# Probability transposes of the attention moved from TensorE to SyncE's DMA queue

### What does this kernel compute?

```python
def dilated_group_attention(q, k, v, window, dilation):
    ...
    s = jnp.einsum('bdnqhe,bdnkhe->bdnhqk', qb, kk).astype(jnp.float32) * (HEAD_DIM ** -0.5)
    ...
    s = jnp.where(valid[None, None, :, None], s, NEG_INF)
    m = jnp.max(s, axis=-1, keepdims=True)
    p = jnp.exp(s - m)
    l = jnp.sum(p, axis=-1, keepdims=True)
    o = jnp.einsum('bdnhqk,bdnkhe->bdnhqe', p, vv) / l
    ...
ATTN_GROUPS = ((128, 1), (512, 4), (2048, 16))   # window, dilation; 4 heads of 64 each
```

### What was edited?

Blocks 28 to 45 of the first sequence and 8 to 45 of the second have their probabilities turned by a DMA transpose, issued by SyncE in its iteration ix-2, straight from `prob` to `probT`; `pt` and `ptcopy` are left out for them, and whoever waited for these waits for the DMA's semaphore. The transpose always covers all 1024 columns, also where only half of them hold probabilities that are used. The third group's weights, one request of 1536 KB at block 14, become four at blocks 14, 17, 20 and 23.

```diff
@@
+        BY_DMA = ((28, 46), (8, 46))
+
+        def turned_of(q):
+            return sum((hi - lo) // 2 for lo, hi in BY_DMA[:q])
+
+        def by_dma(q, ix):
+            return BY_DMA[q][0] <= ix < BY_DMA[q][1]
+
+        def pts(q, ix):
+            return q * NBLK + ix + 1 - 2 * turned_of(q) - max(0, min(ix + 1, BY_DMA[q][1]) - BY_DMA[q][0])
+
+        def wait_turned(e, q, ix):
+            e.wait_ge(sg[f"fT{ix % 2}_in"], 16 * (turned_of(q) + (ix - BY_DMA[q][0]) // 2 + 1))
@@ pv
-                e.wait_ge(sg["b_ptcopy"], n + 1)
+                if by_dma(q, ix):
+                    wait_turned(e, q, ix)
+                else:
+                    e.wait_ge(sg["b_ptcopy"], pts(q, ix))
@@ pe_b
-                if ix >= 1:
+                if ix >= 1 and not by_dma(q, ix - 1):
                     pt(ix - 1)
@@ softmax
-                if ix >= 2:
-                    e.wait_ge(sg["b_pt"], n - 1)
+                if ix >= 2 and by_dma(q, ix - 2):
+                    wait_turned(e, q, ix - 2)
+                elif ix >= 2:
+                    e.wait_ge(sg["b_pt"], pts(q, ix - 2))
@@ pool_b
-                if ix == 14:
-                    e.wait_ge(sg["b_proj"], N0 + 16)
-                    e.dma_start(out=wqs[0][:], in_=wqkv[2]).then_inc(sg["wg2_in"], 16)
+                if ix in (14, 17, 20, 23):
+                    c = (ix - 14) // 3 * 1536
+                    if c == 0:
+                        e.wait_ge(sg["b_proj"], N0 + 16)
+                    e.dma_start(out=wqs[0][:, c:c + 1536], in_=wqkv[2][:, c:c + 1536]).then_inc(sg["wg2_in"], 16)
@@ sp_b
+            def turn_prob(ix):
+                n = q * NBLK + ix
+                e.wait_ge(sg["b_exp"], 2 * n + 2)
+                e.wait_ge(sg["b_pv"], n - 1)
+                e.dma_start_transpose(out=probT[ix % 2][:].rearrange("p (c t) -> p c t", c=8), in_=prob[ix % 2][:]).then_inc(sg[f"fT{ix % 2}_in"], 16)
+
             for ix in range(NBLK):
@@ behind the load of a block's state, ahead of the SSM loads
+                if ix + 2 < NBLK and by_dma(q, ix + 2):
+                    turn_prob(ix + 2)
```

More of the change, by code:

```diff
@@ L854, in proj_qk @@
                 wait_h(e, q, ix)
-                e.wait_ge(sg[f"wg{BLOCKS[ix][0]}_in"], 16 * (q + 1))
+                e.wait_ge(sg[f"wg{BLOCKS[ix][0]}_in"], (16, 16, 64)[BLOCKS[ix][0]] * (q + 1))
                 if ix >= 1:
@@ L913, in pt @@
                 e.wait_ge(sg["b_exp"], 2 * n + 2)
-                if ix >= 1:
-                    e.wait_ge(sg["b_ptcopy"], n)
+                if pts(q, ix) > 1:
+                    e.wait_ge(sg["b_ptcopy"], pts(q, ix) - 1)
                 for h in range(4):
@@ L1150, in ptcopy @@
                 n = N0 + ix
-                e.wait_ge(sg["b_pt"], n + 1)
+                e.wait_ge(sg["b_pt"], pts(q, ix))
                 if ix >= 2:
@@ L1483, in pe_d @@
                         e.wait_ge(sg["b_qkT"], (q + 1) * NBLK)
-                        e.wait_ge(sg["b_ptcopy"], (q + 1) * NBLK)
+                        e.wait_ge(sg["b_ptcopy"], pts(q, NBLK - 1))
                         e.wait_ge(sg["b_attn"], 8 * (q + 1))
@@ L1653, in dve_f @@
             if n >= 2:
-                e.wait_ge(sg[f"fT{p}_in"], 16 * (n // 2))
+                e.wait_ge(sg[f"fT{p}_in"], 16 * (turned_of(NSEQ) + n // 2))
             e.scalar_tensor_tensor(out=h2tm[p][:], in0=xf[p][:], scalar=frs[p][:, 0:1], in1=gain1[:], op0=ALU.mult, op1=ALU.mult).then_inc(sg["f_normed"], 1)
@@ L1757, in pe_ffn @@
                 for p in range(2):
-                    e.wait_ge(sg[f"fT{p}_in"], 16 * 2 * (blk + 1))
+                    e.wait_ge(sg[f"fT{p}_in"], 16 * (turned_of(NSEQ) + 2 * (blk + 1)))
                 for c in range(NFC):
```

### Where does the old version spend its time?

How to read it: one execution, slowest core, us unless ns; L and a number is a source line. 1 busy time by engine, 2 the same in 40 slices (tenths; PEclk the granted TensorE clock), 3 DMA queues, 4 the chain that set the end, 5 groups by cost and what they waited for, 6 DMA issues and landing times.

```text
span 2041.8 us, 36466 instructions; the slowest of 8 cores (2031.4 to 2041.8 us)
## 1 busy us (share of the span) xinstructions
PE 1926.9 (94%) x11486; PEld 1006.7 (49%) x11486; DVE 928.6 (45%) x1986; ACT 828.4 (41%) x1694; POOL 387.2 (19%) x704
## 2 busy tenths in 40 slices
PE   4998888999999998889999999999999999999998
PEld 2565666444446676644444444444444444444443
DVE  4966678455555468754454132222323232322322
ACT  4765567334456556742242232323223132323211
POOL 5867665000003346510000200000000000000000
PEclk8999999999999999999999999999999999999999
DMA  7456566944454415682345982130303121121201
GB/s 186 123 149 164 149 183 179 180 134 140 139 131 94 112 50 164 168 174 103 104 122 106 208 157 79 32 114 27 119 11 83 52 83 62 48 98 32 93 0 62
DMA packets 128376, 225.32 MB, mean 110 GB/s; under 512 B 60352, under 2 KB 84544, under 8 KB 124096
## 3 DMA queue, kind: packets, MB, share of 16 engines
q1 hardware_dynamic: 118912, 176.32, 27.8%
q0 software_dynamic: 9280, 46.66, 13.3%
HBM read 202.27 MB, written 56.85 MB: 127 GB/s over the span
## 4 chain that ended last, share of the span: by engine, by line
PE 78%; DVE 6%; issue 5%; ACT 5%; DMA 4%; POOL 1%; SPq 0%; DVEq 0%; ACTq 0%; POOLq 0%
PE bank L1768 15%; PE bank L1775 15%; PE bank L1805 14%; PE bank L1390 8%; PE bank L859 5%; PE bank L1529 4%; PE bank L872 3%; PE bank L659 3%; PE bank L1507 2%; PE bank L1500 2%; DMA xst<-x 2%; PE bank L1493 1%; PE bank L919 1%; PE bank L884 1%; DVE bank L1134 1%
## 5 line engine op out<-in xcount | busy, mean ns | idle before, releaser
L1768 PE MATMUL bank<-h2fm,wgu 128*128 128x512 bf16 x1408 | 332.6, 379 | 0.0
L1775 PE MATMUL bank<-h2fm,wgu 128*128 128x512 bf16 x1408 | 332.6, 379 | 0.0
L1746 DVE TENSOR_TENSOR actb<-silu,bank 128x512 bf16<-128x512 f32 x176 | 121.1, 688 | 424.7 <-PE bank L1775 412.2
L1805 PE MATMUL bank<-wd,actb 128*128 128x512 bf16 x1342 | 290.9, 379 | 0.5 <-DVE xr L1726 0.5
L1710 ACT ACTIVATE silu<-bank 128x512 f32<-128x512 f32 x176 | 105.1, 597 | 407.2 <-PE bank L1768 406.9
L1390 PE MATMUL bank<-h_fm,dpw 128*128 128x512 bf16 x1024 | 233.4, 380 | 6.2 <-ACT sA L1543 5.5
L1768 PEld LDWEIGHTS bank<-h2fm,wgu 128*128 128x128 bf16 x1408 | 137.7, 98 | 166.2
L1775 PEld LDWEIGHTS bank<-h2fm,wgu 128*128 128x128 bf16 x1408 | 137.7, 98 | 166.2
L1805 PEld LDWEIGHTS bank<-wd,actb 128*128 128x128 bf16 x1342 | 131.3, 98 | 159.0 <-issue 1.0
L859 PE MATMUL bank<-wg,h_fm 128*128 128x512 bf16 x768 | 187.6, 388 | 3.6 <-DMA wg<-wqkv 1.8
L1039 ACT ACTIVATE prob<-bank,ob 128x256 bf16<-128x256 f32 (+1 forms) x384 | 136.5, 427 | 96.1 <-DVE ob L1134 84.2
(11 more groups left out here) (192 smaller groups left out, 2624.0 us busy)
## 6 DMA issues: line engine op xcount, KB each, us to landing
xst<-x SPq DMA_DIRECT2D x32, 512.0 KB, 7.1
xres<-x SPq DMA_DIRECT2D x32, 512.0 KB, 5.3
x1buf<-xres SPq DMA_DIRECT2D x32, 512.0 KB, 4.2
xf<-x1buf SPq DMA_DIRECT2D x32, 512.0 KB, 4.3
xr<-x1buf SPq DMA_DIRECT2D x32, 512.0 KB, 3.7
out<-xr SPq DMA_DIRECT2D x32, 512.0 KB, 2.9
dpw<-wdp POOLq DMA_DIRECT2D x8, 1664.0 KB, 14.3
maty<-ssm_mats SPq DMA_DIRECT2D x16, 768.0 KB, 5.6
```

Source lines behind the costliest of these rows:

```text
L1746: e.tensor_tensor(out=AC3[:, c, :], in0=silu[m % 2][:], in1=banks[2 + m % 2][:, :], op=ALU.mult).then_inc(sg["f_act"], 1)
L1768: ins = e.matmul(banks[m % 2][:, :], lhsT=W[:, kc, cs], rhs=H2[:, kc, :], start=kc == 0, stop=kc == 7)
L1775: ins = e.matmul(banks[2 + m % 2][:, :], lhsT=W[:, 8 + kc, cs], rhs=H2[:, kc, :], start=kc == 0, stop=kc == 7)
L1805: ins = e.matmul(bF[k % 3][:, :], lhsT=AC3[:, c, i * 128:(i + 1) * 128], rhs=WDF[c][:, half * 512:(half + 1) * 512], start=c == 0, stop=c ...
```

### How long did it take before?

| quantity | value |
|---|---|
| time, median of 3 runs | 2042.59 us (2041.36 to 2243.84) |
| the profiled execution's own time | 2043.37 us |
| its span on the slowest core, all cores | 2041.8 us, 2031.4 to 2041.8 us |
| busy share of the span: PE, DVE, ACT, POOL | 94%, 45%, 41%, 19% |
| chain that ended last: PE, DVE, issue, ACT, DMA | 78%, 6%, 5%, 5%, 4% |
| 650 to 750 us (u projection beside the second attention): PE busy, DMA share | 97.9 us of 100, 0.36 and 0.28 |
| 750 to 800 us: PE busy, DVE busy, DMA share | 45.64 us of 50, 40.98 us, 0.44 |
| 800 to 850 us: PE busy, DVE busy, DMA share | 42.07 us of 50, 37.59 us, 0.57 |
| 330 to 350 us (end of the first attention): PE busy, DVE busy, DMA share | 18.08 us of 20, 17.32 us, 0.70 |

### What happened to the run time?

Run time went up by 3.9%.

The changed kernel takes 2121.07 us (median of 4 runs, 2118.25 to 2127.21). Against the kernel before, the ratio is 1.0389, 95% interval [1.0375, 1.0402]: some 80 us slower, and far outside the forecast range. In some executions of most of these kernels the cores of one die run at a lower granted clock and take longer; the ratios leave these executions out, and leaving them out of the medians given here moves none of them by more than 1.1 us.

A forecast was written before the change was run, and what follows sets the result against it. The prediction took TensorE to bound the attentions beside the u projection, and elsewhere the loop from scores over maxima, exponentials and product. It summed 2043 - 17 + 15 = 2041 us, range 2019 to 2064 us.

The forecast's parts named there:

- a gain of 17 us: Both attentions: 316 transposes off TensorE, 25.6 us; 10 us back where TensorE is the limit, 7 us of the rest.
- a loss of 15 us: Both attentions: SSM tables and matrices late by 2 to 6 us each, with late transposes 15 us lost.
- the size of the loss from late loads: First attention: some four tables and the last matrices late; second: one or two of each; 2 to 6 us each.
- a transpose that meets a weight stream: Where weights stream, transposes wait like a 132 KB load that took 10.7 us; counted within the 15 us lost.
- 18 blocks and 10 us: Second sequence, where TensorE is the limit: removed transposes come back in full over about 18 blocks, 10 us.
- the busy time of a transpose, 0.081 us: TensorE's cost of each removed transpose, 20.4/252 = 0.081 us; 316 transposes make 25.6 us.
- The other 7 us of the forecast: Attention blocks where TensorE is not the limit: half of the remaining transpose time counted as gain, 7 us.
- transposes are hidden beside the u projection: Blocks with the u projection, 5.85 us apart: a DMA transpose landing in 2.8 us should be hidden.
- some 4.7 us from exponentials to product: Blocks with the u projection: about 4.7 us pass from exponentials to product, enough to hide a 2.8 us transpose.
- The way to slower that the prediction named: In the weight traffic every late table and transpose holds the whole loop, eight or ten times 6 us: 2085 us.
- The case in which all late loads hide: SSM loads and transposes: if all late loads hide, the kernel takes about 2024 us.

### Why was the prediction wrong?

The forecast was 2041 us, the 2043 us of the kernel before with a gain of 17 us and a loss of 15 us; measured were 2121 us.

**The main cause of the result is the order of SyncE's queue.** The change puts a wait for the exponentials of block ix+2 into SyncE's iteration ix, ahead of the loads of SSM tables and matrices there, and from index 34 on these were placed for a SyncE that ran two blocks earlier. The waits alone, with all transposes left on TensorE, cost 51 us (2092.9 us against 2041.7). The loads moved two indices up, everything else as changed, gave back 47 us (2074.3 against 2121.1), and no wait for them was left. Transposes that meet weight streams are the second cause: up to 34 us.

**The failed step is the size of the loss from late loads.** The prediction saw the mechanism, and named which loads would come late, but counted 2 to 6 us for each and 15 us for all, late transposes among them. The changed kernel waited 67.5 us for these loads alone: 45.8 us in six waits for tables, 14.5 us in two and 7.2 us in one for matrices. What it lacked was a subtraction for each load: time to land less the lead from issue to use. A table was issued at 343.19 us and needed at 344.73 us, so nearly the whole landing of 12.7 us was waited for, 11.1 us. A landing of 12.2 us stood in the rows of the kernel before; with a lead of 1.5 us it gives 10.7 us for each, and for the four tables of the first attention about 43 us, an estimate that is too high: there the trace has 27.8 us in four waits, 11.1 us twice where the tables took 13.0 and 12.7 us to land, and 2.5 and 3.1 us where they took 5.7 and 6.1 us. The order alone doesn't make all of the 67.5 us: with the waits of SyncE and no transpose by DMA they were 41.8 us.

**The second mis-sized term is a transpose that meets a weight stream.** The prediction took 10.7 us for its landing, from a small load at the end of the first attention, and left it in the same 15 us. On the slowest core the last but one transpose of the second sequence was issued beside two weight requests of 1664 KB and took 33.3 us to land, and TensorE stood still for 28.3 us; on the other seven cores the longest such wait was 17.0 to 20.3 us. With blocks 44 and 45 alone back on TensorE the changed kernel took 2087.3 us, 34 us less; with the loads already early the same edit was worth 17 us. The transposes of blocks 36 to 43 meet the two earlier streams: with early loads, blocks 44 and 45 on TensorE and one of these streams taken away, the longest wait there fell from 9.3 to 3.0 us and the kernel came from 2057.5 to 2048.5 us. With all transposes from block 36 on back on TensorE it took 2035.2 us.

The weights' queue moved 46.66 MB in 9,280 packets on the page before, 5 KB each, and a transpose is 1,056 packets of some 250 bytes (the changed kernel's queue carried 14.7 MB more in 59,136 packets). The Trainium skill says on its page DMA: Bandwidth & Descriptors, section Queues, rings and completion order, that each DMA engine takes turns between the queues it has work for, a whole packet at a time. By that rule many small packets alternate with large ones and end about when the stream ends; the trace agrees so far as the transpose that took 33.3 us landed at 957.5 us, and the later of the two requests beside it at some 956.8 us, 32.0 us after its issue. No run here varied the packets' size, so this is the likely mechanism and not a shown one.

**The gain was real and smaller.** Beside the u projection the prediction counted 18 blocks and 10 us. From block to block the period fell from 5.85 to 5.40 us; over 15 blocks 87.3 us became 81.5 us, 5.8 us less. The term was sized by the busy time of a transpose, 0.081 us. The period says 0.45/8 = 0.056 us. In the trace neighbouring matmuls overlap: eight transposes stand with 0.61 us from 661.76 us on, and the next matmul begins at 662.21 us, 0.45 us later. The other 7 us of the forecast, for half of the transposes elsewhere, have no single run of their own; with blocks 28 to 35 and 8 to 35 turned by DMA, the whole kernel gained 6.5 us (ratio 0.9956 [0.993, 0.9982], 4 to 14 us), and on the profiled cores the second attention took 257.1 us instead of 266.9. VectorE's busy time fell by 31.0 us with its 56 copies; no run shows what these alone are worth. That transposes are hidden beside the u projection held, though the lead was misread: it was put at some 4.7 us from exponentials to product, and before the change the exponentials of a block ended at 668.26 us and its product began at 676.40 us, 8.1 us later.

**The way to slower that the prediction named came true.** It said that late tables and transposes in the weight traffic might hold the whole loop eight or ten times for 6 us, 2085 us in all. It was nine waits for the SSM loads of 7.5 us on average, and 31.4 us for transposes on top. Its parts were listed, and were then discounted to 15 us without a row that supported the discount: seven to nine late loads at 2 to 6 us are 14 to 54 us without any transpose. The case in which all late loads hide was put at about 2024 us, where 2043 - 17 gives 2026; nothing hangs on it.

### What carries over to other kernels?

A wait put into a DMA queue's program delays every request behind it. Before adding one, list each later load with its new issue time, its landing time in that stretch, and its use, and count the difference in full where the engine that needs the load stands still for it. Transposes by DMA were cheap here where no large weight stream ran, and cost up to 28.3 us of waiting where one did: end them before the weights start, or keep those blocks on TensorE. Price removed matmuls by the change of the period, not by their busy time.

### What did the runs show of the hardware?

- A DMA transpose of 128x1024 bf16 between two SBUF tiles took SyncE 1.22 us to issue and landed in 2.8 us at best and 3.4 us in the median of all 56; beside weight requests it took up to 33.3 us to land and up to 25.0 us to issue. Such an issue holds the requests behind it in SyncE's program: after one of 10.0 us, begun at 847.68 us, the matrices behind it left at 857.82 us.
- Over 56 transposes SyncE's queue was busy for 115.5 us more of all 16 DMA engines (32.2% of 2121.6 us less 27.8% of 2041.8 us), 2.1 us for one. The 256 KB make 127 GB/s in those 2.1 us, and other traffic beside them is in that figure. On the page before, the same queue moved 176.32 MB in 27.8% of 2041.8 us, 311 GB/s; at that rate 2.1 us are some 640 KB, an estimate.
- The idle stretches cost clock too. From 930 to 960 us, where TensorE waited for the last but one transpose, its granted clock was 0.58, the 1.2 GHz level for most of the stretch:

```profile
930.00:960.00 30.00, 2.28 (x16) 1.34 (x17) 1.56 (x10) 0.35 (x2) 0.07 (x1) 0.58 0.99 121
```

The columns are the stretch and its length, busy us of PE, PEld, DVE, ACT and POOL with their instructions, granted clock, DMA share and GB/s. The first eight matmuls of a gate after it took 3.09 us, where eight take 1.73 us at the upper level, 2.4 GHz; some 1.4 us lost, small beside that wait. Over all restarts it is more. The matmuls on the `maty` matrices, which stand right behind the late tables, took 80.3 us in the changed kernel and 67.6 us before, and 76.5 us with SyncE's waits alone. In that run TensorE had as many matmuls as before, 11,486, and was busy for 8.1 us more. In the changed kernel this hides what was saved: the group of the probability transposes has 26.9 us less, and TensorE's busy time only 4.4 us.
